# A two-block transformer on 8 cores: bias tables loaded from one stored line, reversed queries, another order of the first loads, and the condition vector as one row

## The diff under test

The bias: POOL stores `bias_vec` once, as it is (`bias_line`, 8 rows of 796 numbers), and loads the tables with five loads whose access pattern steps one element for each partition. A query's stretch must then start one element later than its neighbour's before it, so query rows stand in the tables from last to first, for each block of 128. The four query chunks of the window attention are therefore written reversed (`backwards`, over all 256 columns), the scores take their columns from the other end, and the output is reversed back when it is copied to `mixed`.

The loads: `rel`, `const1`, `w_f` and `b_f` are issued by POOL instead of ACT, ahead of them the two for the bias. Modulation tiles 0 and 1 are issued after the store of the line and after x has landed; tiles 2 and 3 behind the table loads, in the common loop.

The condition: it is loaded as one row, Silu runs on that row, PE spreads it to 128 partitions (`ones[0:1]` times the row, two halves), and DVE copies both halves from PSUM to `cond`. On PE and DVE the bias and the condition come before the squares of x.

```diff
@@ -192,6 +192,12 @@
     put("bucket", hot)
...
     return out
+def backwards(a):
+    step, n = a.ap[-1]
+    return bass.AP(a.tensor, a.offset + step * (n - 1), list(a.ap[:-1]) + [[-step, n]])
@@ -378,11 +384,11 @@
         flat = psum[:, :, :].rearrange("p b n -> p (b n)")
...
         names = """
-            first_landed vec_landed squares_added ident_landed consts_landed second_landed ones_set bias_summed bias_vec_set bias_stored
+            first_landed vec_landed squares_added ident_landed consts_landed second_landed ones_set bias_summed bias_vec_set bias_stored bias_in_landed
             bias_tables_landed squared norm_summed rstd_set normed_set
...
             forget_done forget_taken forget_set forget_exp cum_set cum_turned cum_spread fox_tables_set
-            cond_set ada_used scores_done scores_read max_set exp_done probs_set probs_turned probs_t_set
+            cond_row_set cond_spread cond_set ada_used scores_done scores_read max_set exp_done probs_set probs_turned probs_t_set
             attended mixed_set modulated resid_set silu_set ffn_act_set ffn_high_set ffn_low_set
@@ -486,38 +492,28 @@
         def _(pool):
...
             nc.gpsimd.memset(eps[:, :], EPS).then_inc(s["ones_set"], 1)
-            pool.dma_start(cond[:, :], cond_row.partition_broadcast(P)).then_inc(s["cond_landed"], 16)
+            pool.dma_start(rel_sb[0:BUCKETS, :], rel).then_inc(s["bias_in_landed"], 16)
+            pool.dma_start(consts1[0:BUCKETS, FEW_ROWS:], const1[0:BUCKETS, FEW_ROWS:]).then_inc(s["bias_in_landed"], 16)
+            pool.dma_start(cond[0:1, :], cond_row).then_inc(s["cond_landed"], 16)
+            pool.dma_start(w_f_sb, w_f).then_inc(s["first_landed"], 16)
+            pool.dma_start(bf_sb[0:HEADS, :], b_f).then_inc(s["first_landed"], 16)
+            pool.wait_ge(s["bias_vec_set"], 2)
+            pool.dma_start(bias_line, bias_vec[0:HEADS, :]).then_inc(s["bias_stored"], 16)
+            for q in range(4):
+                pool.wait_ge(x_landed[q], 16)
             for j in range(2):
                 pool.dma_start(ada_slots[:, j, :], w_ada[j]).then_inc(ada_landed[j], 16)
-            pool.wait_ge(s["bias_vec_set"], 2)
-            def rows(section, nk):
-                at, _, _, u0 = section
-                vector = bias_vec[0:HEADS, :]
-                return bass.AP(vector.tensor, vector.offset + at - u0, [vector.ap[0], [-1, P], [1, nk]])
-            def store(table, k0, nk, section):
-                pool.dma_start(table[:, :, k0:k0 + nk], rows(section, nk)).then_inc(s["bias_stored"], 16)
-            store(bias1_rows, 0, P, BIAS_OWN)
-            store(bias1_rows, P, P, BIAS_PREV)
-            store(bias1_rows, 2 * P, META, BIAS_META1)
-            store(bias0_rows, 0, P, BIAS_OWN)
-            store(bias0_rows, P, META, BIAS_META0)
+            pool.wait_ge(s["bias_stored"], 16)
+            for table, k0, nk, at in ((bias1, 0, P, BIAS_OWN[0]), (bias1, P, P, BIAS_PREV[0]), (bias1, 2 * P, META, BIAS_META1[0]),
+                                      (bias0, 0, P, BIAS_OWN[0]), (bias0, P, META, BIAS_META0[0])):
+                shifted = bass.AP(bias_line.tensor, bias_line.offset + at, [[1, P], [N_BIAS, HEADS], [1, nk]])
+                pool.dma_start(table[:, :, k0:k0 + nk], shifted).then_inc(s["bias_tables_landed"], 16)
             def fetch_modulation(j):
...
-            fetch_modulation(2)
-            fetch_modulation(3)
-            pool.wait_ge(s["bias_stored"], 16 * 5)
-            for table, stored in ((bias1, bias1_rows), (bias0, bias0_rows)):
-                pool.dma_start(table[:, :, :], stored.rearrange("h q k -> q h k")).then_inc(s["bias_tables_landed"], 16)
-            for j in range(4, N_ADA):
+            for j in range(2, N_ADA):
                 if j == ADA_EARLY + 2:
@@ -564,10 +560,9 @@
                 nc.scalar.preload_act_table_set("natural_log_exp_and_others")
...
             act.dma_start(vec[:, :], vectors).then_inc(s["vec_landed"], 16)
-            act.dma_start(w_f_sb, w_f).then_inc(s["first_landed"], 16)
-            act.dma_start(bf_sb[0:HEADS, :], b_f).then_inc(s["first_landed"], 16)
-            act.dma_start(rel_sb[0:BUCKETS, :], rel).then_inc(s["first_landed"], 16)
-            act.dma_start(consts1[0:BUCKETS, FEW_ROWS:], const1[0:BUCKETS, FEW_ROWS:]).then_inc(s["first_landed"], 16)
+            act.wait_ge(s["cond_landed"], 16)
+            nc.scalar.activation(cond[0:1, :], cond[0:1, :], ACT.Silu).then_inc(s["cond_row_set"], 1)
+            log_exp_tables()
@@ -608,13 +603,10 @@
                 act.wait_ge(s["tile_used"], t + 1)
...
-            act.wait_ge(s["cond_landed"], 16)
-            nc.scalar.activation(cond[:, :], cond[:, :], ACT.Silu).then_inc(s["cond_set"], 1)
             act.wait_ge(s["ones_set"], 2)
...
                 square(squares[:, 2 * q:2 * q + 2, :], resid[:, 2 * q:2 * q + 2, :])
-            log_exp_tables()
             factors((rstd, bank[7][:, 0:N1], N1, D))
@@ -631,7 +623,7 @@
...
                 n = qk1_cols(j)
-                evacuate(T_QK1 + j, qk[:, j, 0:n], bank[(R_QK1 + j) % 4][:, 0:n], scale=DH ** -0.5 if n == N2 else 1.0)
+                evacuate(T_QK1 + j, backwards(qk[:, j, 0:n]) if j < 4 else qk[:, j, 0:n], bank[(R_QK1 + j) % 4][:, 0:n], scale=DH ** -0.5 if n == N2 else 1.0)
                 if j == 1:
@@ -868,18 +860,24 @@
...
             stay_warm(bank[0], 5)
-            for q in range(4):
-                sum_paired(q, N1)
-            squared[0] += 4
-            pe.wait_ge(s["first_landed"], 16 * 4)
+            pe.wait_ge(s["bias_in_landed"], 16 * 2)
             hot = cst1("bucket", BUCKETS)
...
                              start=True, stop=True).then_inc(s["bias_summed"], 1)
+            pe.wait_ge(s["cond_row_set"], 1)
+            for half in range(2):
+                ins = nc.tensor.matmul(bank[2 + half][:, :], ones[0:1, :], cond[0:1, 512 * half:512 * (half + 1)], start=True, stop=True)
+            ins.then_inc(s["cond_spread"], 1)
+            for q in range(4):
+                sum_paired(q, N1)
+            squared[0] += 4
+            pe.wait_ge(s["cond_set"], 2)
             for j in range(N_QK1):
...
                 if j == 1:
+                    pe.wait_ge(s["first_landed"], 16 * 2)
                     for c in range(DC):
@@ -924,7 +922,7 @@
                 for h in range(4):
...
                     rows = slice(half * DH, half * DH + DH)
-                    lhs, rhs = ((qk[rows, c, q0:q0 + P], qk[rows, 4, k0:k0 + nk]) if kind == 0
+                    lhs, rhs = ((qk[rows, c, P - q0:2 * P - q0], qk[rows, 4, k0:k0 + nk]) if kind == 0
                                 else (qk[rows, 5 + c, q0:q0 + P], qk[rows, 9 + c, k0:k0 + nk]))
@@ -1261,27 +1259,27 @@
...
                     if j == 0:
-                        dve.wait_ge(s["cond_set"], 1)
+                        dve.wait_ge(s["cond_set"], 2)
                     dve.wait_ge(ada_landed[j % 2], 16 * (j // 2 + 1))
...
+            dve.wait_ge(s["bias_summed"], 1)
+            m = cst1("bmask", HEADS)
+            nc.vector.tensor_tensor(bias_vec[0:HEADS, 0:512], bank[4][0:HEADS, :], m[:, 0:512], ALU.add).then_inc(s["bias_vec_set"], 1)
+            nc.vector.tensor_tensor(bias_vec[0:HEADS, 512:N_BIAS], bank[5][0:HEADS, 0:N_BIAS - 512], m[:, 512:N_BIAS],
+                                    ALU.add).then_inc(s["bias_vec_set"], 1)
+            dve.wait_ge(s["cond_spread"], 1)
+            for half in range(2):
+                nc.vector.tensor_copy(cond[:, 512 * half:512 * (half + 1)], bank[2 + half][:, :]).then_inc(s["cond_set"], 1)
             for q in range(4):
...
             layer_input(0, "pre_mix", resid, normed1, N1)
-            dve.wait_ge(s["first_landed"], 16 * 4)
-            dve.wait_ge(s["bias_summed"], 1)
-            m = cst1("bmask", HEADS)
-            nc.vector.tensor_tensor(bias_vec[0:HEADS, 0:512], bank[4][0:HEADS, :], m[:, 0:512], ALU.add).then_inc(s["bias_vec_set"], 1)
-            nc.vector.tensor_tensor(bias_vec[0:HEADS, 512:N_BIAS], bank[5][0:HEADS, 0:N_BIAS - 512], m[:, 512:N_BIAS],
-                                    ALU.add).then_inc(s["bias_vec_set"], 1)
@@ -1345,7 +1343,7 @@
                     if h < HEADS - 1:
...
                 if h == 5:
-                    dve.wait_ge(s["bias_tables_landed"], 16 * 2)
+                    dve.wait_ge(s["bias_tables_landed"], 16 * 5)
                     add_bias(0)
@@ -1362,7 +1360,8 @@
                 q0 = TILE_COLS[qt][0]
...
                 c = 4 * kind + 2 * g
-                nc.vector.tensor_copy(mixed[:, c:c + 2, q0:q0 + P], attend_bank(u)[:, 0:2 * P].rearrange("p (c q) -> p c q", q=P)).then_inc(s["mixed_set"], 1)
+                taken = attend_bank(u)[:, 0:2 * P].rearrange("p (c q) -> p c q", q=P)
+                nc.vector.tensor_copy(mixed[:, c:c + 2, q0:q0 + P], taken if kind else backwards(taken)).then_inc(s["mixed_set"], 1)
```

8 lines of the change are left out of this document (4 added, 4 removed).

## The computation

```python
# first block, window attention: one bias per head and distance
d_w = qi + BLOCK - ki                      # query minus key
b_w = tab[t5_bucket(d_w)].transpose(2, 0, 1)
s_w = jnp.where(valid_w, einsum(qr, kw) * scale + b_w, NEG_INF)
s_m = einsum(qr, km) * scale + tab[t5_bucket(d_m)]       # meta tokens
p = softmax_with_sink(concatenate([s_m, s_w]), sink)
f_b = proj[..., OFF_VB:] + b_forget        # gate of the other attention
# second block, used only there
c_act = jax.nn.silu(c)                     # c: 1024 numbers
mod = c_act @ w_ada + b_ada                # 6 x 1024 outputs
```

## Where the time went without the edit

| | |
|---|---|
| runs (us) | 605.97, 612.24, 652.51; median 612.24 |
| the profiled execution: time, span of its slowest core (core 3) | 611.21, 609.4 |
| spans of the 8 cores | 595.4 to 609.4 |
| busy on core 3: PE, DVE, ACT, POOL | 477.2 (78%), 339.8 (56%), 209.5 (34%), 107.1 (18%) |
| mean granted TensorE clock on core 3 | 0.898 |
| DMA | 134.72 MB, mean 221 GB/s |

### One profiled run, no edit

How to read it: one execution, slowest core, us unless ns; L and a number is a source line. 1 busy time by engine, 2 the same in 40 slices (tenths; PEclk the granted TensorE clock), 3 DMA queues, 4 the chain that set the end, 5 groups by cost and what they waited for, 6 DMA issues and landing times.

```text
span 609.4 us, 8300 instructions; the slowest of 8 cores (595.4 to 609.4 us)
## 1 busy us (share of the span) xinstructions
PE 477.2 (78%) x3331; PEld 371.7 (61%) x3331; DVE 339.8 (56%) x691; ACT 209.5 (34%) x385; POOL 107.1 (18%) x140
## 2 busy tenths in 40 slices
PE   6891059989998999999998999979988500365495
PEld 2681059866894999999998999847634300010022
DVE  1840046897545677788786665695323607983302
ACT  3630104288654554454454444452321001000000
POOL 1210011100000011111110110210000660775810
PEclk9696559999999999999998999999979755689988
DMA  8899987720481489899998898797613695899990
GB/s 241 278 68 105 138 295 241 237 90 2 162 228 50 143 264 305 298 295 318 289 303 270 270 269 272 230 323 204 233 58 151 222 262 205 240 312 330 306 307 29
DMA packets 38054, 134.72 MB, mean 221 GB/s; under 512 B 4928, under 2 KB 5312, under 8 KB 37856
## 3 DMA queue, kind: packets, MB, share of 16 engines
q0 software_dynamic: 19616, 71.43, 41.1%
q1 hardware_dynamic: 18000, 62.35, 33.1%
q10 hardware_dynamic: 400, 0.42, 0.3%
HBM read 132.33 MB, written 1.84 MB: 220 GB/s over the span
## 4 chain that ended last, share of the span: by engine, by line
PE 56%; DMA 17%; DVE 12%; POOL 5%; another core or an unknown queue 5%; issue 3%; ACT 3%; SPq 0%; DVEq 0%; POOLq 0%
PE psum L860 10%; PE psum L862 10%; PE psum L861 10%; DMA ada_slots<-w_ada 9%; DMA v_rows<-down_experts,expert 5%; PE psum L1010 4%; PE psum L1009 4%; PE psum L1011 3%; POOL v_rows L534 3%; PE psum L1042 3%; PE psum L955 2%; DMA resid<-x_t 2%; PE psum L1203 2%; POOL u_rows L534 2%
## 5 line engine op out<-in xcount | busy, mean ns | idle before, releaser
L860 PE MATMUL psum<-x_high,w_high 128*128 128x256 f32 (+1 forms) x592 | 171.3, 289 | 40.3 <-DVE ring_low L1236 34.4
L862 PE MATMUL psum<-x_high,ring_low 128*128 128x256 f32 (+1 forms) x592 | 169.2, 286 | 0.0
L861 PE MATMUL psum<-x_low,w_high 128*128 128x256 f32 (+1 forms) x592 | 169.2, 286 | 0.0
L860 PEld LDWEIGHTS psum<-x_high,w_high 128*128 128x128 f32 x592 | 114.0, 193 | 46.4 <-issue 43.2
L1236 DVE TENSOR_TENSOR ring_low<-ring,w_high 128x1024 fp32r<-128x1024 f32 x96 | 116.4, 1220 | 35.4 <-ACT w_high L595 35.4
L595 ACT ACTIVATE w_high<-ring 128x1024 fp32r<-128x1024 f32 x96 | 101.1, 1055 | 74.5 <-DMA ring<-weights 27.2
L862 PEld LDWEIGHTS psum<-x_high,ring_low 128*128 128x128 f32 x592 | 114.2, 193 | 0.0
L861 PEld LDWEIGHTS psum<-x_low,w_high 128*128 128x128 f32 x592 | 113.7, 192 | 0.1
L1203 PE MATMUL psum<-v_rows,weighted 128*32 128x512 f32 x128 | 52.2, 698 | 63.1 <-issue 48.1
L1267 DVE CUSTOM_DVE_ANT_0 ada_slots<-ada_slots,cond 128x1024 f32<-128x1024 f32 x48 | 58.5, 1220 | 64.9 <-DMA ada_slots<-w_ada 64.9
L1203 PEld LDWEIGHTS psum<-v_rows,weighted 128*32 128x32 f32 x128 | 10.9, 120 | 103.9 <-issue 81.0
(11 more groups left out here) (237 smaller groups left out, 493.7 us busy)
## 6 DMA issues: line engine op xcount, KB each, us to landing
ring<-weights SPq DMA_DIRECT2D x110, 512.0 KB, 5.9
ada_slots<-w_ada POOLq DMA_DIRECT2D x48, 512.0 KB, 6.4
late<-weights POOLq DMA_DIRECT2D x12, 512.0 KB, 10.9
ring<-weights_q SPq DMA_DIRECT2D x8, 384.0 KB, 4.0
bias_rows<-bias_vec POOLq DMA_DIRECT2D x3, 512.0 KB, 28.0
small_sb<-small POOLq DMA_DIRECT2D x1, 1536.0 KB, 10.1
resid<-x_t SPq DMA_DIRECT2D x4, 272.0 KB, 6.3
bias<-bias_rows POOLq DMA_DIRECT2D x1, 1088.0 KB, 8.6
```

The lines of the kernel that those rows point to most:

```text
L860: nc.tensor.matmul(b[:, 0:n], cut_cols(high, c), xh, start=(c == 0), stop=False)
L861: nc.tensor.matmul(b[:, 0:n], cut_cols(high, c), xl, start=False, stop=False)
L862: ins = nc.tensor.matmul(b[:, 0:n], cut_cols(low, c), xh, start=False, stop=(c == DC - 1))
```

## On the chip

Run time went down by 5.4%.

| | before | after |
|---|---|---|
| median of the runs (us) | 612.24 (605.97 to 652.51) | 575.14 (574.54 to 582.61) |
| ratio, 95% interval | | 0.946 (0.941 to 0.951) |
| the profiled execution: time, span of its slowest core | 611.21, 609.4 (core 3) | 577.86, 576.1 (core 4) |
| first weight product, mean of the cores | 22.4 | 27.2 |
| from there to the first score product | 97.0 | 60.5 |

The change is faster by 5.4%, and the time lies where the prediction put it. The last three lines cut the program where the prediction cut it (front, gap, rest); each is the mean over the 8 cores of one profiled execution. The gap gave 36.5 us, the start took 4.8 of it back, the rest is as it was.

What follows compares the result with a forecast made beforehand. PE was taken as the bound, except for a gap where it idled 34.4 us because modulation tile 2 queued behind five bias stores. 611.2 - 37.0 (stores) + 1.0 (start) = 575.2 us, other terms zero; range 568 to 588.

Steps and rivals of the forecast that it cites:

- term 1: Five bias stores on POOL's queue go: PE loses 34.4 us of idle and 2.6 of slow restart, together 37.0 us.
- term 2: Table loads from about 16 us take 5.2, at most 10 us; modulation tile 2 lands at 38.4, nothing waits.
- the 44 from which they were to matter: Table loads finished at 44 us, 28 us after their start: the point where their delay begins to matter.
- second rival: Table loads cost as much as the stores, so the gap before PE's tile 7 moves: about 602 us; chance 0.08.
- third rival: All DMA engines reading the same eight lines make it slower than before: 627 us at 22 GB/s; chance 0.02.
- term 3: Modulation tiles 0 and 1, issued at about 14 instead of 2 us, still come in time for DVE: zero.
- term 5: Reversed columns in four evacuations and four copies touch the same elements: zero; if doubled, 4 x 0.4 us hide beside PE.
- term 4: Re-ordered start, bias and condition before the sums of squares: -0.6, +1.1 or +8.3 us, taken as +1.
- middle case: Start of the program: inputs in at 8.5 us, last sum ends at 16.5 instead of 15.4, +1.1 us.
- late-start rival: DVE and PE wait for const1 before anything of x: +8.3 us, 582.5 (581 to 588); chance 0.12.
- The signs named: Expected in the changed profile: x at about 9 us, first weight matmul near 22.5, first score product near 84.
- wrong if PE's first tile starts after 28: One of two signs against the prediction: PE's first weight tile starting later than 28 us.

Runs made afterwards that it cites:

- line_only: Kernel before, with the stored line, five table loads and reversed queries; start and condition as before: 577.48 us, ratio 0.948.
- front_only: Changed kernel, with the five stores and two loads of before in place of the line, and queries in their order: 600.98 us, ratio 0.988.
- combined: Changed kernel with rel, const1 and condition row on ACT's queue, row first and spread first on PE, bias_vec written behind the adds of the squares: ratio 0.936.
- the stores runs: Kernel before, its five stores reading one aligned column without shift: 601.28 us; or reading 128 partitions instead of 8, shift kept: 584.49 us.
- inputs_on_act: Changed kernel with the loads of rel, const1 and the condition row issued on ACT's queue instead of POOL's: 570.23 us, ratio 0.937.

## Review

### Why the prediction was right, and where it was not

**Stores (term 1), right.** 37.0 us predicted, 36.5 measured in the mean of the cores. DVE's and PE's waits went, and so did the slow restart: granted clock 0.96 from 28.1 to 88.6. line_only and front_only show how it is made up: 29.2 us by the stores' going alone, the rest only together with the early `bias_vec`.

**Tile 2 in time (term 2), right in its result, wrong in the loads' size.** The loads started at 21.35 instead of 16, because the start was late, and took 16 us, not at most 10: 0.28 engine-us for 4 KB instead of 0.20, and beside SP's weights. They were in by 38.5, ahead of the 44 from which they were to matter. The late start helped: tile 2's fetch went out at 38.03, not at 32, and DVE took the tile at 46.30, where the kernel before wanted it at 40.4, so the loads had about 6 us more to spare than the prediction counted. How near it is without that, three runs show: loads at 28.5 to 31.2 cost 7.3 to 8.8 us, and in combined, with the start 8.0 us earlier, even loads at 20.6 cost 1.2. The second rival's premise, that the shift made the stores dear, is answered by the stores runs as far as they go: a seventh of their time. The third rival, 128 partitions reading the same few lines, wanted less than 27 GB/s; 1664 KB in 16 us are about 106 GB/s.

**Modulation tiles 0 and 1 (term 3) and reversed columns (term 5), right.** DVE waited for neither tile. An evacuation to `qk` takes 386 ns in the median as before, a copy to `mixed` 424 ns against 425, and from the first score product on the program is as long as before (482.7 against 483.2).

**The start (term 4), mis-sized: +1 predicted, +4.8 measured, +6.6 between the two slowest cores** (28.16 against 21.52). This is the step of the prediction that failed. For the two slowest cores, step by step against the middle case, whose first weight product is at 16.5 + 6.1 = 22.6:
- inputs in at 11.49 instead of 8.5: +3.0. I divided 1.5 MB by 259 GB/s as if the queue had the engines alone; SP's weight tiles follow x at once, and from 2 to 12 us SP's queue, x and the weights, held 76.7% of the 16 engines and POOL's 16.1%. x itself came at 11.6. inputs_on_act shows that the same bytes can come 3.5 us sooner.
- bucket products and spread 6.16 instead of 5.0: +1.2, all at the lower level of the clock, behind 3.9 us of idle.
- copies and adds 2.7 instead of 3.0: -0.3.
- from the last add to the first weight product 7.8 instead of the 6.1 that I took over from before: +1.7. Before, PE summed three quarters of the squares while the last part of x was on its way, 2.11 us out of the path, and only the last behind it (PE's timeline):

```profile
12.13 2.11 PE L836 MATMUL psum<-squares,ones 128*128 128x272 f32 x6 [3.75 <-DVE squares L1273]
15.44 1.27 PE L836 MATMUL psum<-squares,ones 128*128 128x272 f32 x2 [1.21 <-DVE squares L1273]
```

After, all four stand behind the copies, in one piece of 4.01 us (19.36 in the chain above).

Sum 5.6, and 22.6 + 5.6 = 28.2. This is most of the way to the late-start rival (+8.3), which had 12 in 100. The signs named missed with it: x at 9 (11.6), the first weight product near 22.5 (28.16), the first score product near 84 (88.6 on the slowest core). And by its own sign, "wrong if PE's first tile starts after 28", its account of the start is wrong on the slowest core and one other (28.16 and 28.85).

**The time.** 575 predicted, 575.14 measured. The two agree better than the terms do, and that is luck: the profiled executions differ by 33.3 us, not 36.0 (609.4 to 576.1 is +6.6 of start, -37.8 of gap, -2.2 of the rest), and the medians by 37.1. Run to run and core to core the rest moves by some us, and that covered a start term that was 4 us off.
